# When the row buffers are zeroed, and where the first residual is read from, in a two-layer hybrid backbone

**Profiler page.** How to read it: one execution, slowest core, us unless ns; L and a number is a source line. 1 busy time by engine, 2 the same in 40 slices (tenths; PEclk the granted TensorE clock), 3 DMA queues, 4 the chain that set the end, 5 groups by cost and what they waited for, 6 DMA issues and landing times.

```text
span 1404.0 us, 20024 instructions
## 1 busy us (share of the span) xinstructions
PE 1247.6 (89%) x8172; PEld 793.1 (56%) x8172; DVE 626.9 (45%) x1126; ACT 366.2 (26%) x595; POOL 124.9 (9%) x119
## 2 busy tenths in 40 slices
PE   3699898899999988999999966987999986999986
PEld 1477576787877733334343325776789852444443
DVE  2628358776547362122131116485885761221222
ACT  2622124433144310000100115433544620000000
POOL 0000000000004020000000011003960201000000
PEclk9799998999999989999999996999999998999998
DMA  9747994242213389899899983775345489999997
GB/s 380 271 186 321 398 387 185 90 91 86 94 61 122 152 326 387 290 354 347 329 356 389 415 338 149 279 321 210 117 111 176 168 343 387 388 383 397 404 415 301
DMA packets 59887, 382.71 MB, mean 273 GB/s; under 512 B 8913, under 2 KB 11413, under 8 KB 20309
## 3 DMA queue, kind: packets, MB, share of 16 engines
q1 hardware_dynamic: 45584, 345.00, 63.2%
q10 hardware_dynamic: 9748, 18.74, 4.1%
q0 software_dynamic: 4464, 17.71, 3.6%
HBM read 363.84 MB, written 44.84 MB: 291 GB/s over the span
## 4 chain that ended last, share of the span: by engine, by line
issue 22%; PE 21%; DMA 11%; DVE 7%; ACT 2%; POOL 2%; SPq 0%; DVEq 0%; POOLq 0%; ACTq 0%
DMA wexp<-in_expert 7%; PE bank L2421 3%; DMA x_rows<-trow,rowid 3%; PE bank L2015 3%; PE bank L2436 3%; PE bank L2017 3%; PE bank L2016 3%; PE bank L1982 2%; PE bank L2454 1%; DVE wlo L1255 1%; POOL x_rows L770 1%; POOL m_lo L754 1%; DMA stage<-in_in 1%; PE bank L2294 1%; PE bank L2107 1%
## 5 line engine op out<-in xcount | busy, mean ns | idle before, releaser
L2421 PE MATMUL bank<-wexp,xg 128*64 128x512 f32 (+1 forms) x1488 | 263.3, 595 | 5.0 <-DMA wexp<-in_expert 1.9
L2015 PE MATMUL bank<-h_hi,whi 128*128 128x512 f32 (+1 forms) x640 | 228.6, 357 | 21.5 <-DVE wlo L1255 13.3
L2016 PE MATMUL bank<-h_lo,whi 128*128 128x512 f32 (+1 forms) x640 | 222.8, 348 | 0.0
L2017 PE MATMUL bank<-h_hi,wlo 128*128 128x512 f32 (+1 forms) x640 | 222.6, 348 | 0.0
L2421 PEld LDWEIGHTS bank<-wexp,xg 128*64 128x64 f32 (+1 forms) x1488 | 77.8, 125 | 155.6 <-issue 145.0
L1255 DVE TENSOR_TENSOR wlo<-stage,whi 128x2048 fp32r<-128x2048 f32 x56 | 134.3, 2405 | 69.8 <-ACT whi L797 68.2
L2436 PE MATMUL bank<-wexp,act_a 128*32 128x256 f32 (+1 forms) x1072 | 145.1, 488 | 16.3 <-DMA wexp<-in_expert 12.2
L2015 PEld LDWEIGHTS bank<-h_hi,whi 128*128 128x128 f32 x640 | 127.2, 199 | 46.2 <-DVE wlo L1255 18.3
L1255 DVE TENSOR_TENSOR act_a<-act_s,bank 128x256 f32<-128x256 f32 (+1 forms) x47 | 17.1, 365 | 263.9 <-ACT act_s L797 263.9
L2016 PEld LDWEIGHTS bank<-h_lo,whi 128*128 128x128 f32 x640 | 127.0, 199 | 13.8 <-issue 0.5
L2017 PEld LDWEIGHTS bank<-h_hi,wlo 128*128 128x128 f32 x640 | 126.4, 197 | 14.0
(11 more groups left out here) (342 smaller groups left out, 1603.4 us busy)
## 6 DMA issues: line engine op xcount, KB each, us to landing
wexp<-in_expert SPq DMA_DIRECT2D x190, 1024.0 KB, 14.6
stage<-in_in SPq DMA_DIRECT2D x40, 1024.0 KB, 8.6
raw<-in_mod SPq DMA_DIRECT2D x18, 1024.0 KB, 7.9
stage<-in_mod SPq DMA_DIRECT2D x16, 1024.0 KB, 4.9
x_rows<-in_c_zero SPq DMA_DIRECT2D x32, 512.0 KB, 11.0
y_rows<-in_c_zero SPq DMA_DIRECT2D x20, 512.0 KB, 12.1
spare<-in_mod SPq DMA_DIRECT2D x8, 1024.0 KB, 14.4
stage<-in_out SPq DMA_DIRECT2D x8, 1024.0 KB, 4.8
```

The costliest lines, as they stand in the source:

```text
L2015: MM(o, w[0], x_[0], start=start, stop=False)
L2016: MM(o, w[0], x_[1], start=False, stop=False)
L2017: return MM(o, w[1], x_[0], start=False, stop=stop)
L2421: ins = MM(bank[0][g * w:(g + 1) * w, :], x_[:, 2 * j + k, :], weights[:, c], start=(first_ == 0), stop=(last_ == 0))
```

**Starting point.**

| | before |
|---|---|
| time, median of 3 runs | 1407.8 us (1404.36 to 1414.44) |
| profiled execution, span | 1404.0 us |
| TensorE matmul busy | 1247.6 us, 89% |
| VectorE busy / ScalarE busy | 626.9 us / 366.2 us |
| bytes moved by DMA | 382.71 MB, mean 273 GB/s |
| zeros to `x_rows` | 32 transfers of 512 KB, median 11.0 us from issue to landing |
| zeros to `y_rows` | 20 transfers of 512 KB, median 12.1 us |
| copy to `x_spill` | 2 transfers of 2048 KB (one in each layer), median 12.2 us |

**Reference program.**

```python
for l in range(DEPTH):                                   # DEPTH = 2
    hx = modulate(rms_norm(x, g_norm1[l]), sh1, sc1)
    hc = modulate(rms_norm(xc, g_norm1[l]), csh1, csc1)
    zx = hx @ w_in[l]                                    # 1024 x 5120: q, k, v, hyena, conformer, gates
    ...
    x = x + gt1 * branch_merge(zx, o_attn_x, lp)         # residual: x as it came in
    hx2 = modulate(rms_norm(x, g_norm2[l]), sh2, sc2)
    ...
    y = moe(concat([hx2, hc2]), ...)                     # 16 experts, top 2 inside one group
    x = x + gt2 * y[:, :s]
```

**Change tried.** The 20 steps at which zeros are stored now begin at the first gate unit in the order of issue, so that each comes right after the weight load of one of the last 20 units of layer 0; their sizes and their number stay. In layer 0 nothing is stored to `x_spill`, and both halves of the residual are loaded from the input `xT` in DRAM; layer 1 is as before.

```diff
-                    if n == at["in", 2] if l == 0 else i == 6:
-                        if l == 0:
-                            sp.wait_ge(sem("all", "x_in"), 16)
+                    if l > 0 and i == 6:
                         load(l, "spill", x_spill, xT[:, :, :].rearrange("p k n -> p (k n)"))
-                    if l == 0 and at["in", 4] <= n < at["in", 4] + ROWS[0] // P:
-                        b = n - at["in", 4]
+                    if l == 0 and order.first_gate <= n < order.first_gate + ROWS[0] // P:
+                        b = n - order.first_gate
                         for rows_ in (*x_rows, y_rows):
                             if b * P < rows_.shape[0]:
                                 load("all", "rows_zeroed", rows_[b * P:(b + 1) * P, :], A["c_zero"])
                     if n == at["in", 3 if l == 0 else 4]:
 
-                        sp.wait_ge(sem(l, "spill"), 16)
+                        if l > 0:
+                            sp.wait_ge(sem(l, "spill"), 16)
...
-                pool.wait_ge(S("spill"), 16)
-                load("all", "x_back", xT[:, 0:KT // 2, :], x_spill[:, 0:HALF])
+                if l > 0:
+                    pool.wait_ge(S("spill"), 16)
+                x_kept = A["xT"].rearrange("p k n -> p (k n)") if l == 0 else x_spill
+                load("all", "x_back", xT[:, 0:KT // 2, :], x_kept[:, 0:HALF])
...
-                load("all", "x_back2", xT[:, KT // 2:, :], x_spill[:, HALF:])
+                load("all", "x_back2", xT[:, KT // 2:, :], x_kept[:, HALF:])
```

**Effect.** The edit saved 1.2% of the run time.

The changed kernel takes 1392.58 us (median of 4 runs, 1390.05 to 1395.15), beside 1410.8 us for the kernel before in four runs (1404.36 to 1414.44). The ratio is 0.9876, with a 95% interval of 0.9839 to 0.9913: about 1.2% faster. The profiled executions span 1389.0 us and 1404.0 us.

What follows compares the result with a forecast made beforehand. The prediction took TensorE to bound the first layer, with DMA full at 140 to 160 us. Its terms, 5.3 + 1.9 + 3 us of idle time and 2 us of clock, sum to 12 us: 1396 us, range 1385 to 1408 us.

Steps and rivals of the forecast that it cites:

- queueing behind bytes: In-projection, 140 to 160 us: DMA is full (1.02) with zeros queued between weight loads; a modulation load behind zeros costs 5.3 us.
- dropping the copy saves nothing by itself: In-projection of layer 0: removing the 2 MB copy saves little by itself, since no wait on it is on the path.
- The idle time, 5.3 + 1.9 + 3 us: TensorE waits returning: modulation load 5.3 us whole, first gate unit's low part 1.9 whole, half of the softmax's 5.9, 3 us.
- The clock, 2 us: TensorE falls below full clock after the gaps (0.83 and 0.81 over 20 us); 2 us of that counted back.
- the rest moves as a whole: After the gaps, the kernel follows TensorE's in-order path in layer 0, so it should move earlier as a whole.
- the zeros could hold up the gate units: Gate units: up to 1.5 MB of zeros ahead of each load; four units 6 us late would give 1420 us, slower.
- the case that had 0.38: Whole kernel: faster by over 1%, chance 0.38; beside it 0.56 for within 1% and 0.06 for slower by over 1%.

**Why the prediction was right, and which term was too small.**

**The main cause.** Zeros in the DMA queue ahead of two weight loads of the in-projection made these land late; TensorE, which does its matmuls in the same order in both kernels, stood idle and then ran on at a lower clock. The larger part is the load of the first gate unit: with two of the 20 steps of zeros put back right ahead of it, the kernel took 1404.8 us instead of 1392.6. The smaller is the load of a modulation unit that TensorE needs at 149 us: with ten steps put back, six of them ahead of that load, and those two moved, it took 1399.4 us.

**That what comes back is queueing behind bytes: right.** The forecast took the loads to be late because they queue behind zeros. With 36 transfers of 1/16 of the size in the old places SyncE issued the first gate unit's load at 176.87 us and it was rounded 6.2 us later; with six full transfers ahead of it, it was issued at 176.31 us and rounded 14.2 us later. The Trainium skill, "DMA: Bandwidth & Descriptors", section "Queues, rings and completion order", says that each DMA engine takes up the descriptors of one issuer's ring in order; the delay by bytes at nearly equal issue times agrees with it. So does the changed kernel, where zeros right behind that load left it at 8.7 us from issue to rounding, beside 9.0 us in the run with ten steps put back, where no zeros came near it.

**That dropping the copy saves nothing by itself: right.** With the copy kept and the zeros moved the kernel took 1392.3 us.

**The idle time, 5.3 + 1.9 + 3 us: right as a sum, in part by luck.** The wait for the modulation load (5.3 us) and that for the gate unit's low part (1.9 us) went whole, as forecast. The wait for the softmax (5.9 us) went whole too, where half had been counted: ScalarE and VectorE do the first gate unit's split ahead of the softmax, both moved by 15.0 us with that load, and TensorE reached the transposes at 205.0 us without a wait. A new wait of 2.3 us on VectorE appeared near 150 us, which the longer wait for the load had covered. Net, 13.1 - 2.3 = 10.8 us, beside 10.2 forecast: the half that was left out of the softmax and the wait that was not foreseen nearly cancel.

**The clock, 2 us: too small, and the step that was off.** The same 668 matmuls, from the modulation products near 147 us to the first load of the residual, kept TensorE busy for 125.6 us before and 118.3 us after: 7.3 us, not 2. Between the first attention scores and the second transposes of the softmax the mean clock was 0.77 and is 1.00. The forecast counted the dips in two windows of 20 us (140 to 160 us at 0.83, 200 to 220 us at 0.81) for too little: by estimate, 14.71 us of busy time at 0.83 and 13.33 us at 0.81 lose 5 us against full clock. It also left out the 30 us from 220 us on, where the clock was 0.90 and is 1.00: 3 us more by the same estimate. So the gain up to the first load of the residual is 18.5 us instead of 12.

**That the rest moves as a whole: nearly.** The lead is 18.5 us at the first load of the residual, 17.4 us at the first scatter of tokens (513.41 to 496.00 us), 17.2 us at the scatter of the second layer (1156.61 to 1139.46), and 15.0 us at the end of the profiled executions. From that scatter to the end TensorE waited longer for expert weights (12.7 instead of 9.9 us); the cause is not known.

**That the zeros could hold up the gate units: it did not happen.** The forecast's way to a slower kernel was that zeros ahead of closely issued gate loads make these late. The second gate load, issued behind zeros at 175.26 us, was rounded 13.7 us later and ScalarE waited 3.2 us for it, but TensorE did not; from 300 to 400 us it was busy for 98.94 us in both kernels, with DMA at 0.44 instead of 0.26. The last zeros were issued at 403.2 us, 93 us before the scatter that needs them.

**The time.** The forecast of 1396 us was 1407.8 us, the median of three runs, less 12 us. With a fourth run the kernel before is at 1410.8 us, and at 1409.15 us in the 13 runs beside the experiments, so the gain is 16.6 to 18.2 us, about one and a half times the forecast; that 1396 lies only 3.4 us from the measured 1392.6 owes something to a start that was low. The largest chance, 0.56, stood on a change within 1%. The measured 1.2% falls in the case that had 0.38, but its interval (0.9 to 1.6% faster) reaches below 1%.

**What to carry to other kernels.**

Background transfers belong where DMA has room, but what decides is the load that they stand ahead of: here two steps of zeros right in front of one load cost 12.2 us and ten others 6.9 us. Look for the load whose consumer does, next and on the same engine, what the bottleneck needs, and keep the queue before it empty. A long wait of an engine that is not the bottleneck (here ScalarE's 27 us before that load) may mark it, but is only a hint: in the changed kernel ScalarE still waits 17.2 us there, and TensorE does not wait for it. When an idle gap of TensorE is priced, add what the matmuls behind it lose at the lower clock, read over all the windows up to where the clock is 1.00 again: here 7.3 us beside 10.8 us of idle time.

**What the runs showed of the hardware that had not been expected.**

A transfer of 32 KB costs SyncE as long to issue as one of 512 KB: in the run with 36 small transfers in the old places three of them took 1.76 us, where before two of 512 KB took 1.17 us and a third 0.59 us (a pair 1.14 to 1.48 us at other steps). This issue time hardly counted here: the load issued 4.1 us later was rounded only 1.6 us later. Two modulation loads of 1 MB stood ahead of it in the queue; whether they hid the rest was not tried.

Even a gap of 1.9 us on TensorE was followed by a lower clock: in the kernel before, the first gate unit's products began at 200.77 us, after that gap. The next stretches were as follows (us from and to, length, busy time of TensorE with its matmuls, of its weight loads, VectorE, ScalarE and GpSimd, then the mean clock, the DMA share and GB/s):

```profile
200.00:204.00 4.00, 3.23 (x10) 2.60 (x11) 3.96 (x7) 2.92 (x4) 0.00 (x0) 0.76 0.95 403
204.00:208.00 4.00, 4.00 (x16) 3.16 (x16) 3.93 (x6) 0.00 (x0) 0.00 (x0) 0.82 0.94 397
208.00:213.00 5.00, 5.00 (x24) 4.14 (x23) 3.60 (x5) 1.27 (x2) 0.00 (x0) 1.00 1.00 397
...
220.00:224.00 4.00, 4.00 (x15) 3.12 (x16) 3.97 (x5) 1.57 (x3) 0.00 (x0) 0.50 0.00 0
```

The clock was back at 1.00 from 208 to 213 us. After the gap of 5.9 us, from 220 us, it was at 0.50, the level of 1.2 GHz, with TensorE busy for all 4.00 us. The gap of 2.3 us in the kernel after, at 149 to 152 us, was not followed by such a fall (clock 1.00 from 140 to 160 us), so the length of a gap alone did not decide it. The Trainium skill, "TensorE: Matmul & The Clock Gate", Part 1, says that the low level is the default and that activity releases it; the rise back to 1.00 while TensorE was busy agrees with that.
